# Routing gates of 192 tokens by adding DMAs and of 64 by one-hot products, in place of 128 and 128

## The chip, the cores and the metric

The kernel runs on one core of a Trainium2 chip. The metric is the device time of one execution in microseconds (us); the median of 3 runs before is 2929.17 us.

## The reference, cut to what matters

One layer of a decoder runs on 256 prompt tokens and 64 sample tokens. The part that the change touches is the channel mixer at its end (PEER): 8 retrieval heads each choose 16 of 16384 single-neuron experts for every token.

```python
v1, i1 = lax.top_k(s1, PEER_TOPK)
v2, i2 = lax.top_k(s2, PEER_TOPK)
...
sv, si = lax.top_k(cand, PEER_TOPK)
eidx = jnp.take_along_axis(cidx, si, axis=-1)
gate = jax.nn.softmax(sv, axis=-1)
act = jax.nn.gelu(jnp.einsum('td,thkd->thk', xb, wu[eidx]).astype(jnp.float32))
coef = (gate * act).astype(xb.dtype)
return jnp.einsum('thk,thkd->td', coef, wv[eidx])
```

## The kernel before, in words

For the 256 prompt tokens the kernel does not gather rows of `peer_u` and `peer_v`. It multiplies the tokens by all 16384 rows, 128 rows at a time (a key tile), and weighs the result with a dense matrix of gates that is zero nearly everywhere. That matrix is `gd_d` in HBM: 8 blocks of 32 tokens, each with 128 x 128 x 32 numbers (2 MB a block). For the 64 sample tokens it does gather the rows, by indirect DMAs.

The order of the end of the kernel is: the query projection (32 blocks of `w_q`), the U stage (128 key tiles, two blocks of 512 KB of `w_u` each), and the V stage (128 key tiles, two blocks of `w_v` each).

**A key tile of the U stage.** SP loads the two blocks into a ring of 4 buffers `raw` (`load`, L449; the load of block n waits until block n-4 has been split). ACT rounds a block to `w_hi` (`split_hi`, L721, the instruction at L727; it also waits until PE has used block n-4), DVE takes the rest `w_lo` (`split_lo`, L1096, at L1100). PE then makes 48 matmuls (L1812 to L1814). ACT applies gelu (L1055), and stores two key tiles at a time in `act_d` (L1060). ACT and DVE work strictly in the order of their programs, so a block that comes late holds up the gelu behind it, and with that the bank that PE's next tile needs.

**The gates before.** Four select steps (L1616), two heads each, end with a vector of positions `g_at` (L1693 to L1698) and the gates in `R`; `r_done` counts them.
- Tokens 0 to 127: POOL adds their gates to `gd_d` by 128 indirect DMAs (`add_gates`, L688, issued at L690), each of 128 partitions with one number per partition. Each has its own step, head and k of 16. Before the 16 adds of the next head POOL waits until all earlier ones have landed (L702).
- Tokens 128 to 255: 32 groups of 4 tokens. In key tile 52 and every second one after it (`group_at`, L89) DVE and ACT build one-hot operands (`set_hot` L1735, `gate_hot` L1012), in the next key tile PE multiplies them (`spread`, L2299, 4 products at L2305), and ACT copies the result into `gd` (`keep_group`, L1028). Every 8 groups ACT stores 2 MB of `gd` in `gd_d` (L1038).
- The blocks for the DMAs are zeroed much earlier, by ACT, in 8 parts of 1 MB (L806), each beside one tile of the input projection.

**Rows of the sample tokens.** POOL's `ask_row` (L672, issued at L680) gathers 128 rows of 8 KB (1 MB) into one of 3 buffers. It waits until the row tile three before it has been used (L679). DVE multiplies the row tile with the tokens (`dot`, L1600, at L1606), 64 times, spread over key tiles 50 to 119 by `due` (L1772); each dot stands behind the two splits of its key tile in DVE's order. Three row tiles are asked for before the first add. After more than `ALONE` = 96 adds POOL asks for one after every `PACE` = 2 adds. These three kinds of instruction share one queue on POOL, so an add stands behind an `ask_row` that waits for DVE, and an `ask_row` behind the adds.

**The end of U.** After its last load of `w_u`, SP waits for all adds (L536), for the stores of `gd`, then loads the first two chunks of gates and activations (`load_chunk`, L522, the gates at L528) and goes on with `w_v`.

Of the kernel before, what the change touches and what calls it, by code (L numbers as in the profile page):

```python
# [29 lines left out]
U32 = mybir.dt.uint32  # L30
ALU = mybir.AluOpType
# [3 lines left out]
P = 128  # L35
D = 2048
KT = D // P
NP, NB, NS = 256, 8, 8
# [7 lines left out]
PH, PK, TOPK = 8, 128, 16  # L46
# [21 lines left out]
STEPS = PH // 2  # L68
# [1 line left out]
ROWS = 3  # L70
SELECT_AT = 14
PICKED = (26, 49, 76, 103)
TURN_U, GROUP_U, GROUPS = 46, 52, NP // 8
ADDS, ALONE, PACE = 2 * STEPS * TOPK, 96, 2
Z_PARTS = 8
DOT_U, DOT_TILES = 50, 70
ACC_V, ACC_TILES = 2, 114
CHUNK = 8
# [10 lines left out]
def group_at(k):  # L89

    m = k - GROUP_U
    return m // 2 if m in range(0, 2 * GROUPS, 2) else None

# [36 lines left out]
class Place:  # L132
# [8 lines left out]
    def over(self, d):  # L141

        return Place(self.const // d, *[(per // d, reg) for per, reg in self.terms])
# [13 lines left out]
def build(nc, a, o):  # L157
    ctx = ExitStack()
    with ctx:
# [21 lines left out]
        token_at = sb("token_at", [P, TOPK])  # L181
# [3 lines left out]
        at = 0  # L185
# [59 lines left out]
        def over(name, offset, shape, dt=F32):  # L245

            here = ExitStack()
            if offset:
                sb("under_" + name, [P, offset // 4], scope=here)
            t = sb(name, shape, dt, scope=here)  # L250
            here.close()
            return t
# [39 lines left out]
        tz = over("tz", 40000, [P, 16])  # L292

        gelu_st = over("gelu_st", 61440, [P, 2, 2, NP])
        minus_g = over("minus_g", 65536, [P, P])
        rows = over("rows", 69120, [P, ROWS, D])
        acc_s = over("acc_s", 93696, [P, D])
        x_rep = over("x_rep", 101888, [P, D])
        R = over("R", 110080, [P, 3, 5, STEPS, TOPK])
# [2 lines left out]
        coef = over("coef", 114432, [P, SLOTS])  # L302
        idx = over("idx", 114688, [P, SLOTS], U32)
        idxf = over("idxf", 114944, [P, SLOTS])
        T = over("T", 115200, [P, 3, P])
        g_at = over("g_at", 116736, [P, STEPS, 2, TOPK], U32)
        g_atf = over("g_atf", 117248, [P, 2, TOPK])

        gd = over("gd", 20480, [P, 2, PK, 32])
        hot = over("hot", 53248, [P, 2, 2, 4, PK])  # L310
# [9 lines left out]
        ps = ctx.enter_context(nc.psum_tensor("ps", [P, 8, 512], F32))  # L320
# [5 lines left out]
        gd_d = scratch("gd_d", [NP // 32, P, PK * 32])  # L326
# [121 lines left out]
        def _(sp):  # L448
# [86 lines left out]
                load(a["w_u"], n, Place(U0 + n))  # L535
            sp.wait_ge(gates_added, 16 * ADDS)  # L536
            for c in range(2):
                sp.wait_ge(gd_stored[c], 16 * (NP // 128))
                sp.wait_ge(act_stored[c], 16 * (CHUNK // 2))
            load_chunk(0)  # L540
            load_chunk(1)
# [28 lines left out]
        def _(pool):  # L570
# [114 lines left out]

            gate_rows = gd_d.rearrange("b p (n o) -> (b p n) o", o=1)

            def add_gates(step, head, k):  # L688

                pool.indirect_dma_start(  # L690
                    out=gate_rows, out_offset=bass.IndirectOffsetOnAxis(ap=g_at[:, step, head, k:k + 1], axis=0),
                    in_=R[:, 2, head, step, k:k + 1], in_offset=None, compute_op=ALU.add).then_inc(gates_added, 16)

            pool.wait_ge(gates_zeroed, 16 * Z_PARTS)
            for j in range(ROWS):
# [2 lines left out]
            for step in range(STEPS):  # L698
                pool.wait_ge(r_done, step + 1)
                for head in range(2):  # L700
                    if added:
                        pool.wait_ge(gates_added, 16 * added)  # L702
                    for k in range(TOPK):
                        add_gates(step, head, k)
                        added += 1
                        if added > ALONE and added % PACE == 0 and rows_asked < SLOTS:
                            ask_row()
# [10 lines left out]
        def _(act):  # L718
# [309 lines left out]
            def keep_group(m):  # L1028

                half = m // 8 % 2  # L1030
                if m % 8 == 0 and m >= 16:
                    act.wait_ge(gd_stored[half], 16 * (m // 16))
                act.wait_ge(hot_used, m + 3)
                out = strided(gd[:, half, :, :], 4 * (m % 8), [[1, 4], [32, PK]])
                act.copy(out, ps[:, 2 + m % 2, :].rearrange("p (t i) -> p t i", t=4)).then_inc(g_spread, 1)
                if m % 8 == 7:
                    act.wait_ge(g_spread, m + 3)
                    act.dma_start(gd_d[NP // 64 + m // 8], gd[:, half].rearrange("p i t -> p (i t)")).then_inc(gd_stored[half], 16)  # L1038

            def make_hi(i):  # L1040

# [47 lines left out]
        def _(dve):  # L1089
# [526 lines left out]
            def select(step):  # L1616
# [61 lines left out]
                for half in range(2):  # L1678
# [11 lines left out]
                part = slice(step * TOPK, (step + 1) * TOPK)  # L1690
                STT(out=idxf[:, part], in0=R[:, 0, 4, step, :], scalar=float(PK), in1=R[:, 1, 4, step, :],
                    op0=ALU.mult, op1=ALU.add)
                STT(out=g_atf[:], in0=R[:, 0, 0:2, step, :], scalar=float(PK), in1=R[:, 1, 0:2, step, :],  # L1693
                    op0=ALU.mult, op1=ALU.add)
                dve.drain()
                TS(g_atf[:], g_atf[:], 32.0, token_at[:, 0:1], ALU.mult, ALU.add)
                dve.drain()
                dve.tensor_copy(g_at[:, step], g_atf[:])  # L1698
                dve.wait_ge(t_exped, step + 1)
# [27 lines left out]
            def set_tokens():  # L1727

                dve.wait_ge(r_turned, 2)
                dve.wait_ge(const_loaded, 16 * 5)  # L1730
                dve.tensor_copy(T[:], ps[:, 4, 0:3 * P].rearrange("p (k n) -> p k n", k=3))
                dve.drain()
                TS(minus_g[:], T[:, 2, :], -1.0, None, ALU.mult).then_inc(t_set, 1)

# [611 lines left out]
def _lay_out(inp):  # L2346
# [3 lines left out]
    a = {}  # L2350

    def c(x):
        return np.ascontiguousarray(x)
# [53 lines left out]

    a["ident"] = np.eye(P, dtype=np.float32)
    a["iota"] = c(np.broadcast_to(np.arange(P, dtype=np.float32), (P, P)))
    tokens = np.arange(P)  # L2410
    at = (tokens // 32 * (P * PK * 32) + tokens % 32).astype(np.float32)
    a["token_at"] = c(np.broadcast_to(at[:, None], (P, TOPK)))
    a["iota16"] = c(np.broadcast_to(np.arange(TOPK, dtype=np.float32), (P, TOPK)))
    sl = np.array(slopes(), np.float32)
    a["slope"] = c(np.broadcast_to(-sl, (P, G * HG)))
# [54 lines left out]
```

## Time and profile before

| | us |
|---|---|
| median of 3 runs (2928.90 to 2929.29) | 2929.17 |
| the profiled execution, its own time | 2928.68 |
| its span, first to last instruction | 2927.1 |
| mean granted TensorE clock | 0.994 of full speed |
| PE busy, share of the span | 98% |

The span is 1.58 us shorter than the profiled execution's time, which lies 0.49 us under the median. Busy times of PE come from matmuls whose ends are modelled; a group's "x" can count the two halves of one matmul. POOL's spans are rough. "Idle before" is put down to what the profile infers as the releaser.

### The profile page before, as it was taken

How to read it: one execution, taken by the hardware profiler on the slowest of the kernel's cores; microseconds unless marked ns; L12 is line 12 of the kernel's file. 1: busy time of each engine (PE TensorE's matmuls, PEld its weight loads, DVE VectorE, ACT ScalarE, POOL GpSimd, SP SyncE). 2: the span in 40 equal slices, each digit the busy share in tenths (PEclk: the TensorE clock that was granted, in tenths of full speed). 3: DMA queues.
4: the chain of work that ended last, by engine and by line, in shares of the span. 5: the costliest groups of instructions: out<-in, count | busy, mean ns of one | idle time of the engine just before them, and what ended most of it. 6: DMA issues, size and time to landing. Idle time of an engine off the chain costs nothing.

```text
span 2927.1 us, 53085 instructions
## 1 busy us (share of the span) xinstructions
PE 2879.6 (98%) x20681; PEld 2692.4 (92%) x20681; DVE 1985.4 (68%) x2897; ACT 1292.8 (44%) x1701; POOL 519.5 (18%) x406
## 2 busy tenths in 40 slices
PE   8999999999899999999999999999999999999999
PEld 8999999988798899999999999999998888888887
DVE  6638888764333356546788848778865878888875
ACT  5443333554443233333344445555544444444443
POOL 0000000010000011000287827412110111111210
PEclk9999999999999999999999999999999999999999
DMA  7779975468679978776887769999998999999994
GB/s 250 239 267 356 333 278 187 134 237 296 227 290 368 350 278 309 273 264 212 285 217 199 206 206 341 371 364 359 380 359 299 353 357 341 356 351 345 350 346 152
DMA packets 261894, 855.05 MB, mean 292 GB/s; under 512 B 43137, under 2 KB 82081, under 8 KB 240449
## 3 DMA queue, kind: packets, MB, share of 16 engines
q1 hardware_dynamic: 182768, 563.68, 54.5%
q0 software_dynamic: 44832, 245.08, 23.6%
q10 hardware_dynamic: 34096, 43.56, 4.2%
q8 instruction: 136, 2.23, 0.3%
q14 instruction: 62, 0.50, 0.1%
HBM read 800.45 MB, written 139.32 MB: 321 GB/s over the span
## 4 chain that ended last, share of the span: by engine, by line
PE 91%; DMA 5%; DVE 2%; ACT 1%; issue 0%; SPq 0%; DVEq 0%; ACTq 0%
PE ps L1812 21%; PE ps L1814 21%; PE ps L1813 21%; PE ps L2342 8%; PE ps L2340 8%; PE ps L2341 8%; DMA raw<-in_w_u 1%; DMA kv<-in_k_units 1%; DMA raw<-in_w_gate_oproj 1%; PE ps L2305 1%; PE ps L2005 1%; DMA raw<-in_w_memk 1%; PE ps L2000 1%; DVE w_lo L1100 1%; ACT w_hi L727 1%; PE ps L2118 0%
## 5 line engine op out<-in xcount | busy, mean ns | idle before, releaser
L1812 PE MATMUL ps<-xs_hi,w_hi 128*128 128x320 f32 (+1 forms) x4416 | 1328.6, 301 | 7.1 <-DVE xs_lo L1590 4.3
L1813 PE MATMUL ps<-xs_lo,w_hi 128*128 128x320 f32 (+1 forms) x4416 | 1314.9, 298 | 0.0
L1814 PE MATMUL ps<-xs_hi,w_lo 128*128 128x320 f32 (+1 forms) x4416 | 1314.9, 298 | 0.0
L1100 DVE TENSOR_TENSOR w_lo<-raw,w_hi 128x1024 fp32r<-128x1024 f32 x612 | 746.8, 1224 | 664.6 <-ACT w_hi L727 657.2
L727 ACT ACTIVATE w_hi<-raw 128x1024 fp32r<-128x1024 f32 x612 | 646.9, 1059 | 1103.7 <-PE ps L1814 959.6
L1812 PEld LDWEIGHTS ps<-xs_hi,w_hi 128*128 128x128 f32 x4416 | 840.4, 190 | 27.9 <-issue 22.1
L1813 PEld LDWEIGHTS ps<-xs_lo,w_hi 128*128 128x128 f32 x4416 | 840.7, 190 | 0.4
L1814 PEld LDWEIGHTS ps<-xs_hi,w_lo 128*128 128x128 f32 x4416 | 840.1, 190 | 0.0
L2340 PE MATMUL ps<-w_hi,cf_hi 128*128 128x512 f32 x1024 | 398.9, 390 | 0.0
L2342 PE MATMUL ps<-w_hi,cf_lo 128*128 128x512 f32 x1024 | 398.8, 389 | 0.0
L2341 PE MATMUL ps<-w_lo,cf_hi 128*128 128x512 f32 x1024 | 398.8, 389 | 0.0
L690 POOL DMA_INDIRECT gd_d<-R,g_at x128 | 259.7, 2029 | 62.5 <-issue 43.3
L2342 PEld LDWEIGHTS ps<-w_hi,cf_lo 128*128 128x128 f32 x1024 | 192.3, 188 | 39.9
L2341 PEld LDWEIGHTS ps<-w_lo,cf_hi 128*128 128x128 f32 x1024 | 192.3, 188 | 39.8
L2340 PEld LDWEIGHTS ps<-w_hi,cf_hi 128*128 128x128 f32 x1024 | 192.3, 188 | 39.7
L1783 DVE TENSOR_TENSOR w_lo<-raw,w_hi 128x1024 fp32r<-128x1024 f32 x128 | 157.4, 1230 | 77.1 <-ACT w_hi L1073 77.1
L1073 ACT ACTIVATE w_hi<-raw 128x1024 fp32r<-128x1024 f32 x128 | 135.4, 1058 | 153.0 <-PE ps L2342 153.0
L1783 DVE TENSOR_TENSOR w_lo<-raw_more,w_hi 128x1024 fp32r<-128x1024 f32 x124 | 152.3, 1228 | 69.2 <-ACT w_hi L1073 69.2
L680 POOL DMA_INDIRECT rows<-in_v_rows,idx x64 | 93.4, 1459 | 581.6 <-DVE acc_s L1795 564.8
L1073 ACT ACTIVATE w_hi<-raw_more 128x1024 fp32r<-128x1024 f32 x124 | 131.1, 1057 | 142.9 <-PE ps L2342 142.9
L1795 DVE SCALAR_TENSOR_TENSOR acc_s<-rows,coef,acc_s 128x2048 f32<-128x2048 f32 x64 | 150.5, 2352 | 6.3 <-issue 0.4
L1606 DVE SCALAR_TENSOR_TENSOR rows<-rows,x_rep 128x2048 f32<-128x2048 f32 x64 | 146.2, 2284 | 0.0
(331 smaller groups left out, 2360.4 us busy)
## 6 DMA issues: line engine op xcount, KB each, us to landing
raw<-in_w_u SPq DMA_DIRECT2D x256, 512.0 KB, 6.4
raw<-in_w_gate_oproj SPq DMA_DIRECT2D x136, 512.0 KB, 6.4
raw<-in_w_v SPq DMA_DIRECT2D x132, 512.0 KB, 7.0
raw_more<-in_w_v SPq DMA_DIRECT2D x124, 512.0 KB, 5.8
raw<-in_w_proj SPq DMA_DIRECT2D x120, 512.0 KB, 4.9
o_sw_k<-in_sw_k POOLq DMA_DIRECT2D x32, 1020.0 KB, 7.5
o_sw_v<-in_sw_v POOLq DMA_DIRECT2D x32, 1020.0 KB, 7.3
kv<-in_k_units SPq DMA_DIRECT2D x104, 256.0 KB, 6.5
```

The lines of the kernel that those rows point to most:

```text
L690: pool.indirect_dma_start(out=gate_rows, out_offset=bass.IndirectOffsetOnAxis(ap=g_at[:, step, head, k:k + 1], axis=0), in_=R[:, 2, head, ...
L727: A(w_hi[:, s, :], raw[:, s, :], ACT.Copy).then_inc(hi_done, 1)
L1073: A(w_hi[:, n % 4, :], slot, ACT.Copy).then_inc(hi_done, 1)
L1100: TT(w_lo[:, s, :], raw[:, s, :], w_hi[:, s, :].bitcast(F32), ALU.subtract).then_inc(lo_done, 1)
L1783: TT(w_lo[:, n % 4, :], slot, w_hi[:, n % 4, :].bitcast(F32), ALU.subtract).then_inc(lo_done, 1)
L1795: last = STT(out=acc_s[:], in0=rows[:, m % ROWS, :], scalar=coef[:, j:j + 1], in1=acc_s[:], op0=ALU.mult, op1=ALU.add)
L1812: pe.matmul(out, a_hi, b_hi, start=start, stop=False)
L1813: pe.matmul(out, a_hi, b_lo, start=False, stop=False)
L1814: return pe.matmul(out, a_lo, b_hi, start=False, stop=stop)
L2340: pe.matmul(out, cf_hi[:, i % 3, tok], w_hi[:, n % 4, w], start=False, stop=False)
L2341: pe.matmul(out, cf_hi[:, i % 3, tok], w_lo[:, n % 4, w], start=False, stop=False)
L2342: last = pe.matmul(out, cf_lo[:, i % 3, tok], w_hi[:, n % 4, w], start=False, stop=i == P - 1)
```

## The change

Tokens 128 to 191 move from the one-hot products to the adding DMAs. For each step and head POOL now issues 16 adds of 128 partitions (tokens 0 to 127) and then 16 of 64 partitions (tokens 128 to 191): 256 in all, in groups of 32 between the waits. 16 groups of 4 tokens (192 to 255) are left for the products, in key tile 52 and every fourth one after it. `ALONE` is 136 in place of 96, the zeroed parts are 12 in place of 8, and `gd` is stored twice in place of four times.

```diff
@@ -70,9 +70,9 @@
 ROWS = 3
 SELECT_AT = 14
 PICKED = (26, 49, 76, 103)
-TURN_U, GROUP_U, GROUPS = 46, 52, NP // 8
-ADDS, ALONE, PACE = 2 * STEPS * TOPK, 96, 2
-Z_PARTS = 8
+TURN_U, GROUP_U, GROUPS = 46, 52, NP // 16
+ADDS, ALONE, PACE = 4 * STEPS * TOPK, 136, 2
+Z_PARTS = 12
 DOT_U, DOT_TILES = 50, 70
 ACC_V, ACC_TILES = 2, 114
 CHUNK = 8
@@ -89,7 +89,7 @@
 def group_at(k):
 
     m = k - GROUP_U
-    return m // 2 if m in range(0, 2 * GROUPS, 2) else None
+    return m // 4 if m in range(0, 4 * GROUPS, 4) else None
 
 
 
...
@@ -535,7 +535,7 @@
                 load(a["w_u"], n, Place(U0 + n))
             sp.wait_ge(gates_added, 16 * ADDS)
             for c in range(2):
-                sp.wait_ge(gd_stored[c], 16 * (NP // 128))
+                sp.wait_ge(gd_stored[c], 16)
                 sp.wait_ge(act_stored[c], 16 * (CHUNK // 2))
             load_chunk(0)
             load_chunk(1)
@@ -685,11 +685,14 @@
 
             gate_rows = gd_d.rearrange("b p (n o) -> (b p n) o", o=1)
 
-            def add_gates(step, head, k):
-
+            def add_gates(step, t, head, k):
+
+                tokens, group = slice(0, P // (t + 1)), 2 * t + head
                 pool.indirect_dma_start(
-                    out=gate_rows, out_offset=bass.IndirectOffsetOnAxis(ap=g_at[:, step, head, k:k + 1], axis=0),
-                    in_=R[:, 2, head, step, k:k + 1], in_offset=None, compute_op=ALU.add).then_inc(gates_added, 16)
+                    out=gate_rows,
+                    out_offset=bass.IndirectOffsetOnAxis(ap=g_at[tokens, step, group, k:k + 1], axis=0),
+                    in_=R[tokens, 2, group, step, k:k + 1], in_offset=None, compute_op=ALU.add
+                ).then_inc(gates_added, 16)
 
             pool.wait_ge(gates_zeroed, 16 * Z_PARTS)
             for j in range(ROWS):
@@ -700,8 +703,8 @@
                 for head in range(2):
                     if added:
                         pool.wait_ge(gates_added, 16 * added)
-                    for k in range(TOPK):
-                        add_gates(step, head, k)
+                    for n in range(2 * TOPK):
+                        add_gates(step, n // TOPK, head, n % TOPK)
                         added += 1
                         if added > ALONE and added % PACE == 0 and rows_asked < SLOTS:
                             ask_row()
@@ -1035,7 +1038,7 @@
                 act.copy(out, ps[:, 2 + m % 2, :].rearrange("p (t i) -> p t i", t=4)).then_inc(g_spread, 1)
                 if m % 8 == 7:
                     act.wait_ge(g_spread, m + 3)
-                    act.dma_start(gd_d[NP // 64 + m // 8], gd[:, half].rearrange("p i t -> p (i t)")).then_inc(gd_stored[half], 16)
+                    act.dma_start(gd_d[6 + m // 8], gd[:, half].rearrange("p i t -> p (i t)")).then_inc(gd_stored[half], 16)
 
             def make_hi(i):
 
@@ -1690,10 +1693,12 @@
                 part = slice(step * TOPK, (step + 1) * TOPK)
                 STT(out=idxf[:, part], in0=R[:, 0, 4, step, :], scalar=float(PK), in1=R[:, 1, 4, step, :],
                     op0=ALU.mult, op1=ALU.add)
-                STT(out=g_atf[:], in0=R[:, 0, 0:2, step, :], scalar=float(PK), in1=R[:, 1, 0:2, step, :],
+                STT(out=g_atf[:], in0=R[:, 0, 0:4, step, :], scalar=float(PK), in1=R[:, 1, 0:4, step, :],
                     op0=ALU.mult, op1=ALU.add)
                 dve.drain()
-                TS(g_atf[:], g_atf[:], 32.0, token_at[:, 0:1], ALU.mult, ALU.add)
+                for t in range(2):
+                    TS(g_atf[:, 2 * t:2 * t + 2], g_atf[:, 2 * t:2 * t + 2], 32.0, token_at[:, t:t + 1],
+                       ALU.mult, ALU.add)
                 dve.drain()
                 dve.tensor_copy(g_at[:, step], g_atf[:])
                 dve.wait_ge(t_exped, step + 1)
@@ -1728,7 +1733,7 @@
 
                 dve.wait_ge(r_turned, 2)
                 dve.wait_ge(const_loaded, 16 * 5)
-                dve.tensor_copy(T[:], ps[:, 4, 0:3 * P].rearrange("p (k n) -> p k n", k=3))
+                dve.tensor_copy(T[:], ps[:, 4, 0:3 * P].rearrange("p (k n) -> p k n", k=3)[:, :, P // 2:])
                 dve.drain()
                 TS(minus_g[:], T[:, 2, :], -1.0, None, ALU.mult).then_inc(t_set, 1)
 
...
```

## Rows read from the trace of the kernel before

**Rows 1.** The page: span, and busy time of PE over it.

```profile
span 2927.1 us, 53085 instructions
...
PE 2879.6 (98%) x20681; PEld 2692.4 (92%) x20681; DVE 1985.4 (68%) x2897; ACT 1292.8 (44%) x1701; POOL 519.5 (18%) x406
```

**Rows 2.** Windows: stretch, its length, busy us (x) of PE, PEld, DVE, ACT, POOL; PEclk, DMA share, GB/s.

```profile
1600.00:1700.00 100.00, 99.97 (x833) 99.77 (x833) 76.49 (x179) 45.82 (x65) 76.95 (x39) 1.00 0.78 207
...
1757.00:1853.00 96.00, 96.00 (x807) 96.00 (x806) 78.25 (x81) 55.28 (x84) 76.60 (x44) 1.00 1.01 346
1860.00:1960.00 100.00, 99.42 (x834) 99.22 (x833) 80.22 (x87) 57.79 (x88) 20.26 (x15) 1.00 0.97 371
...
2160.00:2195.00 35.00, 34.26 (x285) 33.98 (x284) 20.12 (x18) 14.49 (x19) 4.57 (x4) 1.00 0.95 366
```

**Rows 3.** The chain in order of time (start, us): one-hot products, first and last of 32.

```profile
1761.62 0.89 PE ps L2305 x8
...
2147.05 0.89 PE ps L2305 x8
```

**Rows 4.** Timeline of ACT (start, us): gelu of key tiles 50, 51 and 53.

```profile
1751.16 0.36 ACT L1055 ACTIVATE gelu_st<-ps 128x256 f32<-128x256 f32 x1
...
1756.92 0.36 ACT L1055 ACTIVATE gelu_st<-ps 128x256 f32<-128x256 f32 x1
...
1769.33 0.36 ACT L1055 ACTIVATE gelu_st<-ps 128x256 f32<-128x256 f32 x1
```

**Rows 5.** Line L690 in 1453:1702: ns min/median/max; its busy time; one wait for landing.

```profile
L690 POOL DMA_INDIRECT gd_d<-R,g_at x98: 1549/1952/2757, 1453.1 to 1699.2; - x98
...
1453.00:1702.00 249.00, 198.30 (x98) 1.00 0.80 215
...
1573.05 1.73 POOL L690 DMA_INDIRECT gd_d<-R,g_at  x1 [3.79 <-DMA gd_d<-R,g_at]
```

**Rows 6.** Timeline of POOL: two gathers that waited for DVE, and an add of 0.30 idle.

```profile
1755.00 1.74 POOL L680 DMA_INDIRECT rows<-in_u_rows,idx  x1 [53.22 <-DVE rows L1606]
1757.05 1.57 POOL L690 DMA_INDIRECT gd_d<-R,g_at  x1 [0.30 <-issue]
...
1822.79 1.74 POOL L680 DMA_INDIRECT rows<-in_u_rows,idx  x1 [3.94 <-DVE rows L1606]
```

**Rows 7.** Line L680 in 1757:1853: its instructions and their landing.

```profile
L680 POOL DMA_INDIRECT rows<-in_u_rows,idx x14: 995/1142/1739, 1762.2 to 1849.1; - x14
...
DMA to landing us min/median/max: 7.6/8.8/12.3
```

**Rows 8.** Timeline of DVE: the first and the fourth dot.

```profile
1752.43 2.29 DVE L1606 SCALAR_TENSOR_TENSOR rows<-rows,x_rep 128x2048 f32<-128x2048 f32 x1
...
1770.60 2.29 DVE L1606 SCALAR_TENSOR_TENSOR rows<-rows,x_rep 128x2048 f32<-128x2048 f32 x1
```

**Rows 9.** DMA in 1600:1700: queue q0 (packets, MB, share of 16 engines) and issues.

```profile
q0 software_dynamic: 5329, 0.02, 12.9%
...
raw<-in_w_u SPq DMA_DIRECT2D x34, 512.0 KB, 3.8
...
gd_d<-R,g_at POOLq DMA_INDIRECT x39
```

**Rows 10.** DMA in 1757:1853: issues of `w_u`, KB, median us to landing.

```profile
raw<-in_w_u SPq DMA_DIRECT2D x31, 512.0 KB, 7.9
```

**Rows 11.** Timeline of ACT after a store of `gd`, and PE's idle time behind it.

```profile
1850.96 0.37 ACTq L1038 DMA_DIRECT2D gd_d<-gd  x1
...
1865.22 1.06 ACT L727 ACTIVATE w_hi<-raw 128x1024 fp32r<-128x1024 f32 x1 [6.07 <-DMA raw<-in_w_u]
...
1880.50 0.39 PE L1812 MATMUL ps<-xs_hi,w_hi 128*128 128x256 f32 x1 [0.58 <-ACT gelu_st L1055]
```

**Rows 12.** Windows around the zeroing of `gd_d` (columns of Rows 2).

```profile
270.00:325.00 55.00, 55.00 (x377) 55.00 (x377) 45.52 (x105) 19.18 (x24) 3.41 (x7) 1.00 0.97 351
```

**Rows 13.** Timeline of SP: the first load of gates for V.

```profile
2198.51 0.54 SPq L528 DMA_DIRECT2D gc<-gd_d  x1
```

More of the change, by code:

```diff
@@ L294, in build @@
         gelu_st = over("gelu_st", 61440, [P, 2, 2, NP])
-        minus_g = over("minus_g", 65536, [P, P])
+        minus_g = over("minus_g", 65536, [P, P // 2])
         rows = over("rows", 69120, [P, ROWS, D])
@@ L304, in build @@
         idxf = over("idxf", 114944, [P, SLOTS])
-        T = over("T", 115200, [P, 3, P])
-        g_at = over("g_at", 116736, [P, STEPS, 2, TOPK], U32)
-        g_atf = over("g_atf", 117248, [P, 2, TOPK])
+        T = over("T", 115200, [P, 3, P // 2])
+        g_at = over("g_at", 115968, [P, STEPS, 4, TOPK], U32)
+        g_atf = over("g_atf", 116992, [P, 4, TOPK])
         gd = over("gd", 20480, [P, 2, PK, 32])
@@ L2409, in _lay_out @@
     a["iota"] = c(np.broadcast_to(np.arange(P, dtype=np.float32), (P, P)))
-    tokens = np.arange(P)
-    at = (tokens // 32 * (P * PK * 32) + tokens % 32).astype(np.float32)
-    a["token_at"] = c(np.broadcast_to(at[:, None], (P, TOPK)))
+    tokens = np.arange(NP)
+    at = (tokens // 32 * (P * PK * 32) + tokens % 32).reshape(NP // P, P).T.astype(np.float32)
+    a["token_at"] = c(np.tile(at, (1, TOPK * P // NP)))
     a["iota16"] = c(np.broadcast_to(np.arange(TOPK, dtype=np.float32), (P, TOPK)))
```

## The prediction, made before the change was run

> **What bounds the kernel now.** I read the page first: PE is busy for 98% of the span [rows 1]. So only work taken from PE, or a new wait of PE, can move the time. The windows of the U stage come next [rows 2]: PE is busy for all of 1757:1853, the densest stretch, where adds, gathers and loads of `w_u` run together with the DMA engines at a share of 1.01. It is idle for 0.58 us in 1860:1960 and for 0.74 us in 2160:2195, and DVE, ACT and POOL have room. What the change takes from PE stands in the chain: each one-hot group holds PE for 0.89 us, 32 times [rows 3]. The timeline of ACT says the same: a key tile without a group takes 1756.92 - 1751.16 = 5.76 us, and the next two, with one group between them, 1769.33 - 1756.92 = 12.41 = 2 x 5.76 + 0.89 [rows 4].
>
> **The change part by part.**
>
> *Products.* 16 groups of 0.89 us leave PE: -14.2 us, all of it on the path, since PE waits for nothing in the stretch. The stretch's mean key tile goes from 5.76 + 0.89 / 2 = 6.21 us to 5.76 + 0.89 / 4 = 5.98 us. The one-hot work on DVE and ACT and the copy into `gd` halve too; neither is on the path.
>
> *Stores of `gd`.* Four become two. Behind the first store a block of `w_u` came so late that its split waited 6.07 us, and PE lost 0.58 us [rows 11]; the 0.74 us of rows 2 lie behind the last. A store less is worth 0 to 0.74 us, so two fewer give 0 to -1.3 us; I take -0.6. The same row shows the cushion: a split that is 6.07 us late costs PE 0.58, so PE can bear about 5.5 us.
>
> *Select steps.* One more small DVE instruction in each of 4 steps, on vectors twice as wide. Cover: PE is fully busy with DVE at 76% in 1600:1700 [rows 2]. Taken as 0. Without the cover it would be 4 instructions that are shorter than a dot of 2.29 us [rows 8], so under 9 us.
>
> *Zeroing.* Four more parts of 1 MB, which fall in the stretch behind 325 us. PE is 100% busy while the eight of before are written, at a DMA share of 0.97 [rows 12]. So 0; if the loads of `w_proj` came late there, the price would be like that of a 2 MB store of `gd`, 0.6 us for every two, 1.2 us in all.
>
> *POOL's queue before the dots.* The danger is here. The first gather behind the adds now stands after add 138 instead of 98: 74 adds of 128 partitions, 64 of 64. A full add takes 198.3 / 98 = 2.02 us [rows 5] and 0.30 us of gap [rows 6]. A wait for landing idles 3.79 us [rows 5], 3.5 more than a gap; there are 4, before adds 33, 65, 97 and 129. With h for a half add, the gather goes out at 1453.1 + 74 x 2.32 + 4 x 3.5 + 64 x (h + 0.30) = 1658 + 64 h. Its row tile is wanted by the fourth dot at 1770.6 [rows 8] and lands after 8.8 us [rows 7], so it may go out until 1761.8: h up to 1.62 us. No row shows an add of 64 partitions. If all of it goes with the partitions, h is 1.01 and the gather is ready at 1723; if nothing does, h is 2.02 and it is ready at 1787. I take 1.25: the shortest add, 1.55 us [rows 5], halved, and the 0.47 us by which the mean lies above the shortest kept whole, as time in which POOL is held up. That gives 1738, and the gather waits there for the first dot, as it did before (until 1755, rows 6). Cost 0; at the other bound 1787 - 1762 = 25 us, less the cushion.
>
> *POOL's queue during the dots.* Two full adds and a gather take 2 x 2.32 + 1.14 + 0.30 = 6.1 us [rows 5 to 7], two half adds less; a dot is wanted every 70 / 64 x 5.98 = 6.54 us. So POOL keeps up, and waits for DVE as in the row at 1822.79 [rows 6]. Cost 0.
>
> *DMA load during the dots.* An add occupies 12.9% of 100 us / 39 = 0.33 us of all 16 engines [rows 9]. Before, 30 of them lay beside gathers, then none; now 118 do, 54 full and 64 half (0.17 us if the load goes with the partitions, 0.33 if not; I take 0.17, as every partition is an element of its own). In 1860:1960 the engines moved 371 GB/s [rows 2], of which one store of 2 MB is 21. The other 350 grow with the tile rate to 350 x 6.21 / 5.98 = 363. Two full adds for each dot take 0.66 of 6.54 us, 10% of the engines, two half ones 5%: a need like 363 / 0.90 = 403 and 363 / 0.95 = 382 GB/s without adds. The densest stretch moved 346 beside 30 adds in 96 us, so like 346 / 0.90 = 386, with PE never idle and the blocks landing in 7.9 us [rows 2, 10] against 3.8 us without gathers [rows 9]. The half adds thus lie within what the trace shows, the full ones 4% above it. These last 27 gathers x 6.54 = 177 us: 0 to 7 us lost. I take 1.5, as the row at 371 is no ceiling either and the half adds between let the ring of `raw` catch up.
>
> The Trainium skill's page "DMA: Bandwidth & Descriptors" (section "Where 436 GB/s comes from") speaks against the change: it puts the HBM limit of a core at about 358 GB/s. By it a tile's 363 x 5.98 us = 2.17 MB would take 6.06 us and its adds some 0.4, and about 65 tiles would lose 30 us, for an estimate of 2945 us. The trace does not agree: rows 2 have 371 GB/s over 100 us.
>
> *The end of U.* SP now waits for 256 adds. The last ones stand behind a gather that wants the 59th dot, in key tile 114, about 63 x 5.98 = 377 us behind the first dot at 1752, so at 2129; landed by 2140. SP gets there 14 us earlier than before, at 2198.5 - 14.2 = 2184 [rows 13]. 44 us of cover, cost 0; without it SP's loads of `w_v` stand behind the adds and V starts late by as much.
>
> **Sum.** 2928.68 - 14.2 - 0.6 + 1.5 = 2915.4 us against the profiled execution, which lies 0.49 us below the median: 2915.9 us.
>
> **The rivals.**
> 1. *The DMA engines bound the stretch.* For it: the share of 1.01 in rows 2, and the doubled landing time in rows 10. Against it: no idle PE there. Price: 7 us beside the full adds and up to 5 more if a store of 2 MB (2.1 MB at 386 GB/s is 5.4 us) finds no room: 2922 to 2927. Chance 0.15.
> 2. *The first gather comes late,* the side slower than before. A half add costs POOL as much as a full one; the fourth dot waits 25 us, the splits behind it in DVE's order wait too, and PE loses 25 - 5.5 = 20 us: 2928.68 - 14.2 + 20 = 2934.5, in the median 2935. It begins at h = 1.62 us and eats the gain at about 1.93. For it: a gather of the same 128 partitions moves 2048 times the bytes and takes 1.14 us [rows 7] against 2.02, so bytes are not what POOL's time depends on, and a fixed part is possible. Against it: no fixed part near 1.6 us can hide in an add whose shortest is 1.55. Chance 0.08, spread over 2916 to 2935.
> 3. *The gain is there but a wait of PE takes its place piecemeal* (late gelus, as in rows 11, at each of many tiles): 10 to 20 stalls of 0.6 us, 2921 to 2927. Chance 0.05.
>
> **How the numbers follow.** The forecast has 0.72: its own range is 2913 (no stall left: -14.2 - 1.3, and 0.49) to 2920. The range of 8 in 10 is 2913 to 2923: it takes in most of rival 1 and leaves out its upper end, most of rivals 2 and 3. About 0.2% (5.9 us) is what a measurement of this kernel tells from no change; faster by more means below 2923.3: the forecast, 0.72, and what of the rivals lies below, 0.13. Same gets 0.10, slower 0.05, from rival 2 and what I don't see.
>
> **What would show it.** Right: 16 rows of 0.89 us in the chain; key tiles of 5.76 us three times in four; half adds near 1.25 us; the fourth gather released by DVE, not by "issue", near 1755; the last add before 2140; SP's first load of gates near 2184. Wrong: `w_hi` waiting on `w_u` away from the stores, with PE idle behind late gelus (rivals 1 and 3); dots whose idle time is ended by a landing of `rows` (rival 2); SP's load of gates ended by an add.

## The result, and the profile after

The kernel after takes 2949.34 us in the median of 12 runs (2933.99 to 2961.08), the kernel before 2928.64 beside it (12 runs): a ratio of 1.0068, interval 1.0055 to 1.0081. It is slower, where I forecast 2915.9 and 85% for faster. The profiled execution took 2946.86 us, 18.18 more than that of before.

The page of after (span, PE, and the chain by engine and by line):

```profile
span 2945.3 us, 52809 instructions
...
PE 2871.9 (98%) x20553; PEld 2684.2 (91%) x20553; DVE 1965.9 (67%) x2853; ACT 1254.0 (43%) x1621; POOL 760.1 (26%) x534
...
PE 70%; POOL 19%; DMA 4%; issue 4%; DVE 2%; ACT 1%; SPq 0%; DVEq 0%; ACTq 0%; POOLq 0%
POOL gd_d L691 17%; PE ps L1817 14%; PE ps L1818 14%; PE ps L1819 14%; PE ps L2347 8%; PE ps L2345 8%; PE ps L2346 8%; POOL rows L680 2%; DMA gd_d<-R,g_at 1%; PE ps L2010 1%; PE ps L2005 1%; DMA raw<-in_w_memk 1%; DMA raw<-in_w_gate_oproj 1%; DMA kv<-in_k_units 1%; DMA rows<-in_u_rows,idx 0%
```

PE is busy for 7.7 us less than in [rows 1], yet the span is 18.2 longer. The chain is the new thing: the adds (L691) hold 17% of it, 500 us. They were POOL's spare-time work; now the end is reached through them.

Windows of after (columns of [rows 2]):

```profile
1757.00:1853.00 96.00, 84.65 (x685) 83.93 (x684) 63.93 (x62) 40.73 (x57) 78.76 (x46) 0.96 0.90 296
1860.00:1960.00 100.00, 99.78 (x834) 99.57 (x833) 72.65 (x72) 46.90 (x66) 82.23 (x43) 1.00 1.00 356
1960.00:2060.00 100.00, 91.88 (x737) 90.75 (x736) 72.91 (x73) 47.28 (x68) 85.61 (x44) 0.97 0.98 336
2060.00:2160.00 100.00, 96.11 (x800) 95.56 (x799) 73.57 (x74) 47.70 (x68) 82.84 (x43) 1.00 0.98 333
2160.00:2215.00 55.00, 52.26 (x424) 52.09 (x423) 34.78 (x31) 21.55 (x28) 27.79 (x15) 0.97 0.99 389
```

PE is idle for 96 - 84.65 = 11.35 us in the first window, and for 0.22, 8.12, 3.89 and 2.74 us in the others: 26.3 us, where before had nearly none. Its waits in 1750:2220, the longest of them on PE's timeline, and what DVE's dots waited for:

```profile
PE ps L1817 <- DVE w_lo L1103: 14.7, 8, 7.2
PE ps L2310 <- DVE hot L1747: 11.6, 6, 3.4
```

```profile
1785.30 0.55 PE L1817 MATMUL ps<-xs_hi,w_hi 128*128 128x256 f32 x1 [7.21 <-DVE w_lo L1103]
```

```profile
  DMA rows<-in_u_rows,idx: 100.7, 40
```

Read from the bottom: 40 of the 64 dots wait for their row tile, 100.7 us in all; DVE works in order, so the splits and one-hot operands behind a dot are late; PE waits for those, 14.7 + 11.6 = 26.3 us. The row tiles are late because POOL asks late. POOL's timeline, adds of 64 partitions first, then 10 full ones, then the first gather; and DVE's first and fourth dot:

```profile
1720.43 1.42 POOL L691 DMA_INDIRECT gd_d<-R,g_at  x1 [0.30 <-issue]
1722.15 1.42 POOL L691 DMA_INDIRECT gd_d<-R,g_at  x1 [0.30 <-issue]
1723.88 2.32 POOL L691 DMA_INDIRECT gd_d<-R,g_at  x1 [0.30 <-issue]
...
1747.24 2.00 POOL L691 DMA_INDIRECT gd_d<-R,g_at  x1 [0.30 <-issue]
1754.07 1.57 POOL L691 DMA_INDIRECT gd_d<-R,g_at  x1 [4.83 <-issue]
...
1762.40 3.58 POOL L691 DMA_INDIRECT gd_d<-R,g_at  x1 [0.30 <-issue]
...
1776.30 1.00 POOL L680 DMA_INDIRECT rows<-in_u_rows,idx  x1 [0.30 <-issue]
```

```profile
1750.75 2.29 DVE L1609 SCALAR_TENSOR_TENSOR rows<-rows,x_rep 128x2048 f32<-128x2048 f32 x1
...
1781.72 2.29 DVE L1609 SCALAR_TENSOR_TENSOR rows<-rows,x_rep 128x2048 f32<-128x2048 f32 x1 [12.72 <-DMA rows<-in_u_rows,idx]
```

In [rows 6] the first gather stood at 1755.00, ended by a dot. Here it stands at 1776.30, 25.6 us behind the first dot, and "issue" means that POOL had been busy until then. Where the time went, by SP's first load of gates ([rows 13]):

```profile
2216.68 0.78 SPq L528 DMA_DIRECT2D gc<-gd_d  x1
```

From the first dot to that load after takes 2216.68 - 1750.75 = 465.93 us, before 2198.51 - 1752.43 = 446.08 [rows 8, 13]. The difference, 19.85, and the 1.68 by which the first dot comes earlier make up the whole 18.2. As the products should have saved 14.2 in this stretch, about 34 us were lost in it. 26.3 of these are idle PE. The rest fits the granted clock, which fell towards the lower of its levels (1.2 GHz against 2.4) for a part of three windows in which PE had stood idle, to a mean of 0.96, 0.97 and 0.97, and was 1.00 in the two others: 0.04 x 96 + 0.03 x 100 + 0.03 x 55 = 8.5 us, an estimate. PE's busy time says nearly the same: it should have fallen by 14.2 us and fell by 7.7, so the work that is left took 6.5 us longer.

### The profile page after: what moved, and what is told of

Read it like the earlier page. It is cut to its first block, busy times and chain, and to the rows that moved or that the text cites. A ratio compares the mean times of both kernels' runs of the same rounds, so it can differ in the third digit from the quotient of the medians.

```text
span 2945.3 us, 52809 instructions
## 1 busy us (share of the span) xinstructions
PE 2871.9 (98%) x20553; PEld 2684.2 (91%) x20553; DVE 1965.9 (67%) x2853; ACT 1254.0 (43%) x1621; POOL 760.1 (26%) x534
## 4 chain that ended last, share of the span: by engine, by line
PE 70%; POOL 19%; DMA 4%; issue 4%; DVE 2%; ACT 1%; SPq 0%; DVEq 0%; ACTq 0%; POOLq 0%
POOL gd_d L691 17%; PE ps L1817 14%; PE ps L1818 14%; PE ps L1819 14%; PE ps L2347 8%; PE ps L2345 8%; PE ps L2346 8%; POOL rows L680 2%; DMA gd_d<-R,g_at 1%; PE ps L2010 1%; PE ps L2005 1%; DMA raw<-in_w_memk 1%; DMA raw<-in_w_gate_oproj 1%; DMA kv<-in_k_units 1%; DMA rows<-in_u_rows,idx 0%
## 5 line engine op out<-in xcount | busy, mean ns | idle before, releaser
L1817 PE MATMUL ps<-xs_hi,w_hi 128*128 128x320 f32 (+1 forms) x4416 | 1328.3, 301 | 21.9 <-DVE w_lo L1103 14.7
L691 POOL DMA_INDIRECT gd_d<-R,g_at x256 | 527.2, 2059 | 108.4 <-issue 84.5
L680 POOL DMA_INDIRECT rows<-in_v_rows,idx x64 | 67.4, 1054 | 600.0 <-DVE acc_s L1800 591.8
L1609 DVE SCALAR_TENSOR_TENSOR rows<-rows,x_rep 128x2048 f32<-128x2048 f32 x64 | 146.6, 2291 | 100.7 <-DMA rows<-in_u_rows,idx 100.7
```

The costliest lines, as they stand in the source:

```text
L691: pool.indirect_dma_start(out=gate_rows, out_offset=bass.IndirectOffsetOnAxis(ap=g_at[tokens, step, group, k:k + 1], axis=0), in_=R[tokens ...
L1817: pe.matmul(out, a_hi, b_hi, start=start, stop=False)
```

## The experiments

Five theories stand in the expectations. **A**: the first gather is late, and the dots, splits and PE after it. **B**: the DMA engines are too full. **C**: another part of the change than these costs the time. Later **A'** and **A''** ask whether lateness, once there, is made up or grows. The kernel before is the yardstick of each ratio; the edits are to the kernel after unless another is named. Each time is the median of 4 to 10 runs; each profile is of one of them.

### 1. The gathers begin ten adds earlier

```diff
-ADDS, ALONE, PACE = 4 * STEPS * TOPK, 136, 2
+ADDS, ALONE, PACE = 4 * STEPS * TOPK, 126, 2
```

> The changed kernel with ALONE = 126 in place of 136: the first gather behind the adds goes out about ten adds earlier, near 1749 us instead of 1776, so before the first dot ends. Theory A (POOL's queue: a half add costs nearly a full one, 1.42 against 1.55 us at the shortest, so the first gather is late and the later ones run at POOL's pace): the 11 us of idle PE in 1757:1853 and the drop of the granted clock there go, the dots wait for rows far less than 100 us, and the time is 2918 to 2932 us. Theory B (the extra DMA elements slow the loads of w_u): nothing moves by more than 5 us, 2944 us or more.

Measured: 2915.23 us (2912.46 to 2916.89), 0.9953 (0.9936 to 0.9969). Its POOL timeline, its windows, and what its dots waited for:

```profile
1759.50 1.00 POOL L680 DMA_INDIRECT rows<-in_u_rows,idx  x1 [3.07 <-DMA gd_d<-R,g_at]
```

```profile
1757.00:1853.00 96.00, 96.00 (x805) 96.00 (x804) 76.13 (x77) 48.51 (x70) 74.30 (x45) 1.00 0.99 350
1860.00:1960.00 100.00, 99.93 (x836) 99.73 (x835) 75.59 (x74) 48.92 (x69) 76.65 (x47) 1.00 1.02 368
...
2060.00:2160.00 100.00, 100.00 (x838) 100.00 (x837) 77.53 (x73) 46.85 (x64) 79.61 (x46) 1.00 1.02 371
```

```profile
  DMA rows<-in_u_rows,idx: 0.3, 1
```

The same 256 adds, the same stores, and more DMA traffic per us (a share of 1.02, 371 GB/s) than in after: PE is idle for 0.07 us, and the time is the prediction's, 2.8 us below the range that theory A gave here. B, as the cause of the loss, falls by this. It is also the version that beats both kernels.

### 2. The adds of 64 partitions left out

```diff
-ADDS, ALONE, PACE = 4 * STEPS * TOPK, 136, 2
+ADDS, ALONE, PACE = 2 * STEPS * TOPK, 96, 2
...
-                    for n in range(2 * TOPK):
+                    for n in range(TOPK):
```

> The changed kernel without the 128 adds of 64 partitions (the gates of tokens 128 to 191 are left out) and with ALONE = 96 again: 16 one-hot groups, 128 adds. Both theories: all that is left of the change is the 16 groups taken from PE, 2912 to 2917 us. A third theory C (key tiles without a one-hot group at 5.76 us are too short for the loads or the splits beside the gathers, whatever the adds do): 2922 us or more, with the splits waiting for w_u and PE idle.

Measured: 2914.28 us (2911.64 to 2914.71), 0.9948 (0.9932 to 0.9965). The rest of the change is worth 14.1 us, and C falls.

### 3. The kernel before with a late first gather

```diff
-ADDS, ALONE, PACE = 2 * STEPS * TOPK, 96, 2
+ADDS, ALONE, PACE = 2 * STEPS * TOPK, 127, 2
```

> The kernel before with ALONE = 127 in place of 96: all 128 adds go out ahead of the first gather, which so goes out near 1779 us, as late as in the changed kernel; no add is left for the stretch of the dots. Theory A: the late gather alone costs 12 to 18 us, idle PE and a lower clock in 1757:1853, then nothing more: 2940 to 2947 us. Theory B: no change beyond 3 us of 2928.6, or a little faster, as no adds load the engines beside the gathers.

Measured: 2945.9 us (2944.12 to 2952.92), 1.0057 (1.004 to 1.0074). POOL's first gather, two windows, and PE's longest wait:

```profile
1793.72 0.99 POOL L680 DMA_INDIRECT rows<-in_u_rows,idx  x1 [0.30 <-issue]
```

```profile
1757.00:1853.00 96.00, 76.70 (x623) 76.53 (x622) 59.91 (x65) 42.99 (x67) 42.59 (x27) 0.89 0.77 260
1860.00:1960.00 100.00, 99.99 (x839) 99.79 (x838) 80.80 (x87) 57.65 (x88) 21.64 (x16) 1.00 0.97 369
```

```profile
PE ps L1812 <- DVE w_lo L1100: 19.3, 1, 19.3
```

Not one add more than before, and a late gather alone costs 17.5 us: it is enough for a loss, but for half of the 34 in after. The profile, of the slowest of the four runs (2952.92 us), shows the difference. Here the gather is 38 us behind the first dot, 13 more than in after; one dot waits, PE stands once for 19.3 us, and all is made up at once, since no adds are left between the gathers. After stumbles on to the end of U.

### 4. Adds of 16 partitions in place of 64

```diff
-                tokens, group = slice(0, P // (t + 1)), 2 * t + head
+                tokens, group = slice(0, 16 if t else P), 2 * t + head
```

> The changed kernel with the 128 half adds over 16 partitions in place of 64 (the gates of tokens 144 to 191 are left out): the same number of instructions and waits, a quarter of the DMA elements of the half adds. Theory A: POOL's time for such an add is near 1.3 us at the shortest, the first gather still goes out after 1765 us, and the time is 2934 to 2946 us. Theory B: three quarters of the extra DMA load go, 2914 to 2924 us.

Measured: 2929.44 us (2925.95 to 2937.62), 1.0009 (0.9999 to 1.0019), between the two ranges: a miss for both. Line L691 in 1451:1753, of this kernel and then of after (ns min/median/max):

```profile
L691 POOL DMA_INDIRECT gd_d<-R,g_at x131: 1287/1683/2757, 1452.6 to 1750.9; - x131
```

```profile
L691 POOL DMA_INDIRECT gd_d<-R,g_at x128: 1416/1810/2762, 1451.4 to 1747.2; - x128
```

The shortest add takes 1.55 us with 128 partitions [rows 5], 1.42 with 64, 1.29 with 16. So an eighth of the elements still costs POOL 83% of the time. The gather came at 1771.94, after 1765 as theory A had it, 20.0 us behind the first dot, and dots waited for 61.4 us (31 times). With ALONE at 132 (experiment 5) the gather is as late and the time is 14.6 us longer. The smaller adds are worth that, by POOL's time or by the DMA engines' load; no run tells which.

### 5. Where the gathers begin, in three more places

```diff
-ADDS, ALONE, PACE = 4 * STEPS * TOPK, 136, 2
+ADDS, ALONE, PACE = 4 * STEPS * TOPK, 132, 2
```

> The changed kernel with ALONE = 132: the first gather behind the adds goes out about 13 us behind the first dot, between the 4 us of ALONE = 126 and the 26 us of ALONE = 136. Theory A' (a late row tile costs twice: once as the stall, and then because DVE, which catches up without gaps, holds up POOL's adds, so that POOL stays late): a row tile is wanted 17.6 us behind the first dot and lands after 6 to 9 us, so the edge is at 9 to 12 us; just past it the time is 2917 to 2930 us and dots wait for rows 10 to 70 us in all. Theory A'' (POOL's pace is too slow by itself, whenever the gathers start): the same 2915 us as with ALONE = 126 cannot hold either, but that it did speaks against A'' already; it expects a loss in proportion to the delay, 2915 + 8/21 of 34, 2928 us.

The same line with 96 and with 128:

> The changed kernel with ALONE = 96, the value of the kernel before: the first gather waits for the first dot with 158 adds still behind it in POOL's queue; the gathers take 120 of them along, and 38 are left when the last gather is out, near 2143 us. They take 38 x 2.2 us and two waits, until about 2235 us, while SP reaches its wait for all adds near 2185 us: V starts late by some 50 us, 2955 to 2970 us, with PE idle in one piece at the end of U. A theory by which only the first gather's time matters expects 2915 us.

> The changed kernel with ALONE = 128: two adds and the wait for the landing of the group before come ahead of the first gather, so it goes out 9 to 11 us behind the first dot (4.4 with ALONE = 126, 20 with 132). Theory A' (a row tile has to be asked for 9 to 12 us behind the first dot at the latest; past that the loss feeds itself): at the edge, 2915 to 2924 us; dots wait for rows less than 30 us in all. A theory by which the loss is in proportion to the delay from the first dot (29 us for the 16 us between 126 and 132) expects 2925 us.

| ALONE | first gather behind the first dot, us (one profiled run) | median, us | lowest to highest | ratio |
|---|---|---|---|---|
| 96 | 2.6 (POOL waited 70.5) | 2967.03 | 2965.19 to 2969.93 | 1.0132 (1.0116 to 1.0149) |
| 126 | 4.4 | 2915.23 | 2912.46 to 2916.89 | 0.9953 (0.9936 to 0.9969) |
| 128 | 9.8 | 2928.99 | 2913.17 to 2937.20 | 0.9995 (0.9976 to 1.0014) |
| 132 | 20.0 | 2944.01 | 2937.62 to 2949.85 | 1.0047 (1.0028 to 1.0066) |
| 136 | 25.6 | 2949.34 | 2933.99 to 2961.08 | 1.0068 (1.0055 to 1.0081) |

96 came as expected. 132 missed both theories on the high side (its gather was expected 13 us behind the first dot), and 128 missed A' in the median; its dots waited for 74.2 us where under 30 were expected. 128 is the edge: its 10 runs lie spread over 24 us, the fastest of them at the time of 126. The 12 runs of 136 are spread as far, over 27 us, but none comes near that time. What decides single runs is open. With 96 POOL waits 70 us for the first dot, with 158 adds behind it, and the last adds come too late for the end of U. POOL's first gather, its last add, and SP's first load for V:

```profile
1754.67 1.74 POOL L680 DMA_INDIRECT rows<-in_u_rows,idx  x1 [70.48 <-DVE rows L1609]
...
2231.84 1.42 POOL L691 DMA_INDIRECT gd_d<-R,g_at  x1 [0.30 <-issue]
```

```profile
2234.66 0.38 SPq L525 DMA_DIRECT2D actc<-act_d  x1
```

### 6. Making up for lateness: a gather after every add

```diff
-                        if added > ALONE and added % PACE == 0 and rows_asked < SLOTS:
+                        if added > ALONE and (added % PACE == 0 or rows_asked < 15) and rows_asked < SLOTS:
```

> The changed kernel with ALONE = 136 as it is, but with a gather after every add (not every second) until 15 row tiles are asked for, then every second as before: the first gather is as late as in the changed kernel (26 us behind the first dot), then POOL owes one add less for each gather for a dozen gathers. Theory A': the first stall stays (PE idle 8 to 12 us and a lower clock in 1757:1853), then POOL is ahead again and dots wait no more: 2922 to 2932 us. Theory A'' and any theory by which the pace of the whole stretch is the cause: 2938 us or more.

The same with 11 in place of 15:

> The kernel catch_up with 8 gathers after single adds in place of 12, so four adds fewer are left for the end of U. If catch_up's median of 2935 us, 9 above its profiled run, came from V waiting for the last adds (they landed 7 us before SP asked for them), this gives 2924 to 2928 us with runs that agree; if it came from the stretch (a stall at the start that some runs recover from late), it stays between 2930 and 2940 us with runs 10 us apart.

Measured: 2935.44 us (2926.3 to 2944.43), 1.0027 (1.0017 to 1.0038), 3 us above the range of A' and below that of A''; and with 11, 2926.16 (2922.13 to 2935.23), 0.9992 (0.9982 to 1.0002), as expected in the median, but the runs don't agree: they lie 13 us apart. In the profiled run of the first (2926.3 us, its fastest) the gather stood 27.4 us behind the first dot, no nearer than in after, but dots waited for 19.2 us in place of 100.7:

```profile
  DMA rows<-in_u_rows,idx: 19.2, 6
```

So, in that run, most of what after loses beyond the first stall was lost because POOL stays late. In the profiled run of the second, one of its slower (2932.98 us), dots still waited for 61.1 us.

### 7. More tokens by adds

All 256 tokens by 256 full adds, and no products:

```diff
-TURN_U, GROUP_U, GROUPS = 46, 52, NP // 16
-ADDS, ALONE, PACE = 4 * STEPS * TOPK, 136, 2
-Z_PARTS = 12
+TURN_U, GROUP_U, GROUPS = 46, 52, 0
+ADDS, ALONE, PACE = 4 * STEPS * TOPK, 122, 2
+Z_PARTS = 16
...
-                tokens, group = slice(0, P // (t + 1)), 2 * t + head
+                tokens, group = slice(0, P), 2 * t + head
```

> All 256 adds over 128 partitions and no one-hot products at all (all 256 prompt tokens by adds, 16 zeroed parts, ALONE = 122). PE loses another 14.2 us of work. A': POOL's time for 128 of the adds rises by the 0.13 us between the shortest full and half add, 17 us in all, and a key tile falls to 5.76 us, so that a dot is wanted every 6.3 us, POOL's own pace: if POOL just keeps up 2900 to 2905 us, if it falls behind 2910 to 2935 us. DMA load (theory B): the stretch is bound by the engines, splits wait for w_u and PE stands idle with dots that wait for nothing, 2905 to 2915 us.

Measured: 2958.43 us (2950.86 to 2977.01), 1.0123 (1.0083 to 1.0164): above every range, a miss. Its gather too came late (1772.18). `w_hi` waited for `w_u` for 195.2 us in 1780:2160 (102.0 in after, 37.4 in early_gather), as rival 1 would have it, but as both causes are in this run, it doesn't tell their shares.

```profile
ACT w_hi L729 <- DMA raw<-in_w_u: 195.2, 89, 7.6
```

224 tokens (adds of 96 partitions, 8 groups of products in every eighth key tile), with ALONE at 124 and then at 118:

```diff
-TURN_U, GROUP_U, GROUPS = 46, 52, NP // 16
-ADDS, ALONE, PACE = 4 * STEPS * TOPK, 136, 2
-Z_PARTS = 12
+TURN_U, GROUP_U, GROUPS = 46, 52, NP // 32
+ADDS, ALONE, PACE = 4 * STEPS * TOPK, 124, 2
+Z_PARTS = 14
...
-                tokens, group = slice(0, P // (t + 1)), 2 * t + head
+                tokens, group = slice(0, 3 * P // 4 if t else P), 2 * t + head
```

> Tokens 128 to 223 by 128 adds of 96 partitions, 8 one-hot groups of 4 tokens left (every eighth key tile), 14 zeroed parts, ALONE = 124 so that the first gather goes out ahead of the group's wait. PE loses 8 x 0.89 = 7.1 us more than with 64 partitions. A': an add of 96 partitions costs POOL 0.07 us more (half of 1.55 - 1.42), 8 us in all, and the dots are wanted every 6.4 us: if POOL stays ahead 2907 to 2911 us, if it falls behind the dots or the last adds land after SP's wait near 2177 us, 2912 to 2940 us.

> tokens_224 (224 tokens by adds, the second sixteen of each group over 96 partitions, 8 groups of products) with the gathers beginning after add 118 instead of 124: three gathers more go out before or beside the first dots. Theory A (what decides is whether POOL is late when the dots begin): the first gather is released by a dot, not by POOL's own queue, and the runs lie together at 2905 to 2910, where the three fastest of ten lay before; every dot finds its rows. Theory A' (POOL falls behind during the dots whatever its start: with two adds of 2.1 to 2.3 us, their gaps of 0.30 and a gather of 1.0 to 1.2 it needs 6.1 to 6.7 us for each dot, which is wanted every 70 / 64 x (5.76 + 0.89 / 8) = 6.42 us): dots wait for rows again and the runs keep their spread, 2908 to 2936, with the median near 2918.

Measured: 2920.7 us (2905.66 to 2936.36), 0.9975 (0.9951 to 0.9999), in the range for a POOL that falls behind; and with 118, 2942.83 (2932.92 to 2950.16), 1.0045 (1.0028 to 1.0063). The second was the sharper question. POOL's first gather and one wait for landing, then the dots' wait, and SP's wait for the last adds:

```profile
1755.58 1.75 POOL L681 DMA_INDIRECT rows<-in_u_rows,idx  x1 [19.62 <-DVE rows L1610]
...
2111.24 1.57 POOL L692 DMA_INDIRECT gd_d<-R,g_at  x1 [10.81 <-DMA gd_d<-R,g_at]
```

```profile
  DMA rows<-in_u_rows,idx: 56.3, 28
```

```profile
SPq L525 <- DMA gd_d<-R,g_at: 10.9, 1, 10.9
```

POOL was 19.62 us early when the dots began, and fell behind all the same. Theory A as I had put it (only the start decides) falls; A' is right in that POOL falls behind whatever its start, but the time lies above its range. A part of that was lost elsewhere: POOL ends so late that SP waits 10.9 us for the last adds, the first blocks of `w_v` come late by that, and PE stands for 11.5 us at the end of U. The groups of POOL in 1780:2160 (count | busy us, mean ns | idle before, by releaser), of early_gather, of after, and of this kernel:

```profile
L691 POOL DMA_INDIRECT gd_d<-R,g_at x118 | 235.2, 1993 | 45.4 <-issue 35.0 <-DMA gd_d<-R,g_at 10.4
L680 POOL DMA_INDIRECT rows<-in_u_rows,idx x57 | 66.8, 1171 | 35.9 <-DVE rows L1609 20.7 <-issue 15.2
```

```profile
L691 POOL DMA_INDIRECT gd_d<-R,g_at x111 | 247.5, 2230 | 47.6 <-issue 32.9 <-DMA gd_d<-R,g_at 14.7
L680 POOL DMA_INDIRECT rows<-in_u_rows,idx x55 | 71.1, 1293 | 16.8 <-issue 16.8
```

```profile
L692 POOL DMA_INDIRECT gd_d<-R,g_at x111 | 211.0, 1901 | 59.5 <-issue 32.6 <-DMA gd_d<-R,g_at 26.9
L681 POOL DMA_INDIRECT rows<-in_u_rows,idx x55 | 94.7, 1721 | 16.8 <-issue 16.8
```

Busy and idle time of both lines, without the idle time that DVE's dots end, divided by the gathers, is what POOL needs for a dot: (235.2 + 45.4 + 66.8 + 15.2) / 57 = 6.36 us in early_gather, (247.5 + 47.6 + 71.1 + 16.8) / 55 = 6.96 in after, 6.95 here. A dot is wanted every 6.54 us, here every 70 / 64 x (5.76 + 0.89 / 8) = 6.42. On time, POOL has 0.18 us to spare for each dot, 11 us over all 64; no lateness of 25 us is made up with that. Late, it needs more than it has. (A late POOL is never idle for a dot, so its 6.95 us are the pace that it reached, with its waits for landing in them.)

**Why a late POOL is a slower POOL.** POOL and DVE of after at 2047 us:

```profile
2046.60 0.99 POOL L680 DMA_INDIRECT rows<-in_u_rows,idx  x1 [0.30 <-issue]
2047.89 6.26 POOL L691 DMA_INDIRECT gd_d<-R,g_at  x1 [0.30 <-issue]
```

```profile
2042.69 2.29 DVE L1609 SCALAR_TENSOR_TENSOR rows<-rows,x_rep 128x2048 f32<-128x2048 f32 x1 [3.81 <-DMA rows<-in_u_rows,idx]
...
2047.16 3.49 DVE L1103 TENSOR_TENSOR w_lo<-raw,w_hi 128x1024 fp32r<-128x1024 f32 x3
2050.57 2.29 DVE L1609 SCALAR_TENSOR_TENSOR rows<-rows,x_rep 128x2048 f32<-128x2048 f32 x1
...
2055.01 1.23 DVE L1103 TENSOR_TENSOR w_lo<-raw,w_hi 128x1024 fp32r<-128x1024 f32 x1 [2.15 <-ACT w_hi L730]
```

A dot has waited 3.81 us; then DVE works off what has piled up without a gap, until 2052.87. The add that began at 2047.89 ends at 2047.89 + 6.26 = 2054.15, 1.28 us behind DVE's last instruction, close to the 1.42 of an add left alone. In early_gather no add of 1780:2160 takes over 3.69 us. So a late row tile makes a burst on DVE, the burst lengthens an add, and the next gather is later. The Trainium skill, page "SBUF — State Buffer", section "Who interferes with whom", has a rule for this: a DVE instruction with two inputs in SBUF contends with a GpSimd instruction that reads SBUF, and the pair of ports that the two engines share is "an exclusive lock". `w_lo` and the dot have two such inputs, and these rows agree with it. The same section infers that a `tensor_tensor` does not hold up descriptor generation; `w_lo` is one, and these rows do not agree with that.

The whole timelines of POOL and DVE say more than one row. Of the 256 adds of after, 163 took over 0.06 us more than the shortest of their size (1.55 and 1.42 us). All 163 began while DVE ran an instruction with two inputs (`w_lo`, a dot, a one-hot operand or one of the select steps), and all ended at a fixed distance behind the end of such an instruction: 1.42 to 1.52 us for adds of 128 partitions, 1.28 to 1.32 for 64. With DVE's times shifted by 0.4 us either way, at most one does. In early_gather the same holds for all 169 that were lengthened. An add that ends within a stretch of DVE without a gap is no exception; it got in behind the dot, 1897.42 + 1.45 = 1898.87:

```profile
1894.86 4.01 POOL L691 DMA_INDIRECT gd_d<-R,g_at  x1 [0.30 <-issue]
```

```profile
1895.14 2.28 DVE L1609 SCALAR_TENSOR_TENSOR rows<-rows,x_rep 128x2048 f32<-128x2048 f32 x1
```

Gathers lengthen as well, and by the same rule: 25 of after's 64 and 49 in the kernel of 224 tokens (ALONE at 118) took over 0.12 us more than the shortest, and all ended 0.84 to 0.88 us behind the end of such an instruction. Where the time goes is not the same in every kernel. Of the step from 6.36 us, 0.44 lie with the adds and 0.16 with the gathers in after. In that of 224 tokens the adds and their waits cost POOL as much as on time, and the whole 0.59 lie with the gathers (1171 to 1721 ns above). Why POOL is slower once late is thus shown for single instructions and argued for the sum; no run here took DVE's second input away.

## Why the prediction was wrong, point by point

- **Products, -14.2 us: right.** 14.1 and 13.2 us in experiments 2 and 1 (2914.28 and 2915.23 us).
- **Stores, select steps, zeroing: right,** in so far as those two leave no room for a loss in them; they were not tried one by one.
- **POOL's queue before the dots, "I take 1.25 ... Cost 0": here the prediction failed.** The sum's form was right, the term h was not. In after's first 128 adds the 64 half ones took 1.72 us in the mean and the 64 full ones 2.14, not 1.25 and 2.02 (counted from the timeline in their order). 64 x 0.47 + 64 x 0.12 = 38 us, which takes the gather from the forecast 1738 to 1776: it stood at 1776.30. I had halved the shortest add. Half the partitions took 0.13 us off it, not 0.77. The sentence "no fixed part near 1.6 us can hide in an add whose shortest is 1.55" was true and beside the point: the threshold was a mean of 1.62, and a fixed part of 1.3 with what the mean lies above the shortest is past it.
- **Rival 2, 0.08: what happened,** and larger than its 20 us, which price a single stall: 34 us, with a POOL that stays late and a lower clock. Its own sign was in the rows I had: a gather of 2048 times the bytes took POOL less time than an add [rows 5, 7].
- **POOL's queue during the dots, "POOL keeps up. Cost 0": wrong too.** It needs 6.36 us on time, not 6.1, and 6.96 when late. A spare of 0.18 us was not a cushion. The prediction asked whether POOL keeps up, and not how fast it would catch up.
- **DMA load, +1.5, and rival 1: harmless for 192 tokens with the gathers on time.** A share of 1.02 with PE as good as never idle (experiment 1), and 0.95 us between experiments 1 and 2. Whether it adds to the loss once POOL is late is open (experiment 4).
- **The end of U, cost 0: right** for after, though not by its figures: the last add was forecast for 2129 and stands at 2179.30, behind the late gathers. SP's load is late too, so some 37 of the 44 us of cover are left. With ALONE at 126, where 8 adds stand behind the last gather, it is 18.5 us (2167.40 against 2185.92). The price without cover, named there, is what ALONE at 96 pays.

## What to carry to other kernels

In these runs an indirect DMA issued by POOL, with one number per partition, is priced by the instruction and hardly by its elements, and by what DVE runs when it begins: more of them with fewer partitions each fill the queue nearly as full ones would. So price a new shape by the shortest row only after asking which part of that row is fixed. Where two kinds of work share an in-order queue and one of them feeds a deadline, work out its need per step against the step, on time and late: a spare of a few per cent (0.18 of 6.54 us here) makes up next to nothing, and the constant that says when the feeding starts is worth as much as the whole change (38 us lost, 13 won or 21 lost for 96, 126 and 136). A start that is too early is paid at the other end of the queue.

## What the runs showed of the hardware that was not expected

- POOL's time for an indirect adding DMA of one number per partition: 1.55 us at 128 partitions, 1.42 at 64, 1.29 at 16 (shortest of each).
- The same add took up to 6.26 us where DVE ran without a gap. Every lengthened add of after (163 of 256) began beside a two-input instruction of DVE and ended 1.28 to 1.52 us behind the end of one, within 0.1 us for either number of partitions.
- The core moved 371 GB/s over 100 us at a DMA share of 1.02 with PE busy throughout (experiment 1), as much as in [rows 2] and now with adds among it.
- The same program spreads over 24 us at the edge (ALONE at 128, 10 runs) and over 27 when late (136, 12 runs), while the 4 runs of 126 lie within 4.4 us.
